# One page in sixteen moves from GpSimd's gathers to ScalarE's requests in the compression of a paged cache

### What does this kernel compute?

```python
def nsa_compress(rows, pe, w1, w2):
    B, L, G, D = rows.shape
    r = CMP_LEN // CMP_STRIDE                 # 32 // 16
    n_chunk = L // CMP_STRIDE
    n_cmp = n_chunk - r + 1
    ch = rows[:, :n_chunk * CMP_STRIDE].reshape(B, n_chunk, CMP_STRIDE, G, D)
    blk = jnp.concatenate([ch[:, j:j + n_cmp] for j in range(r)], axis=2)
    blk = blk + pe[:, None, :].astype(blk.dtype)
    flat = jnp.swapaxes(blk, 2, 3).reshape(B, n_cmp, G, CMP_LEN * D)
    return jax.nn.silu(flat @ w1) @ w2

# a sample's rows are the pages that its page table names
def gather_pages(pool, page_table):
    g = pool[page_table]
    return g.reshape((g.shape[0], g.shape[1] * g.shape[2]) + g.shape[3:])
```

### Which lines change?

Of the eight pages of an even round, GpSimd takes four instead of five, SyncE two as before (other ones), ScalarE two instead of one. Odd rounds stay as they are.

```diff
-    SHARES = ((range(0, 5), range(5, 7), range(7, 8)), (range(0, 4), range(4, 6), range(6, 8)))
+    SHARES = ((range(0, 4), range(4, 6), range(6, 8)), (range(0, 4), range(4, 6), range(6, 8)))
```

### Where does the old version spend its time?

How to read it: one execution, slowest core, us unless ns; L and a number is a source line. 1 busy time by engine, 2 the same in 40 slices (tenths; PEclk the granted TensorE clock), 3 DMA queues, 4 the chain that set the end, 5 groups by cost and what they waited for, 6 DMA issues and landing times. The chain is left out here.

```text
span 3156.8 us, 60062 instructions
## 1 busy us (share of the span) xinstructions
PE 2745.2 (87%) x20509; PEld 1796.9 (57%) x20509; DVE 1696.2 (54%) x4124; ACT 836.5 (26%) x2117; POOL 772.7 (24%) x998
## 2 busy tenths in 40 slices
PE   7899996999977999868588598899888869999887
PEld 3344455888866666536355344566466646666533
DVE  3443234998855666534355484543466745555523
ACT  1000000111116665622043211000355524444311
POOL 0000005777730000020356351000111123333100
PEclk9999996999998999968688798999899979999989
DMA  4455686666523222446589664343322059999562
GB/s 175 149 204 168 218 267 197 184 182 179 181 78 103 75 79 61 118 130 243 167 305 305 215 216 164 116 141 102 106 65 65 28 153 365 358 364 356 190 229 80
DMA packets 343783, 558.71 MB, mean 177 GB/s; under 512 B 82766, under 2 KB 227188, under 8 KB 339897
## 3 DMA queue, kind: packets, MB, share of 16 engines
q1 hardware_dynamic: 231928, 323.17, 31.4%
q0 software_dynamic: 56672, 180.62, 17.0%
q10 hardware_dynamic: 54884, 51.09, 5.0%
HBM read 492.93 MB, written 118.25 MB: 194 GB/s over the span
## 5 line engine op out<-in xcount | busy, mean ns | idle before, releaser
L1504 POOL DMA_INDIRECT cmp_pairs<-in_cache_nsa,early_rows x288 | 319.1, 1108 | 315.2 <-POOLq L147 227.7
L1546 PE MATMUL PS<-cmp_xT,early 128*128 128x256 f32 (+1 forms) x1088 | 258.8, 395 | 41.9 <-DVE cmp_xT L1580 41.6
L1580 DVE STREAM_TRANSPOSE cmp_xT<-cmp_pairs 128x2048 f32<-128x2048 f32 x65 | 238.2, 3703 | 41.0 <-DMA cmp_pairs<-in_cache_nsa,early_rows 31.8
L1546 PEld LDWEIGHTS PS<-cmp_xT,early 128*128 128x128 f32 x1088 | 211.7, 205 | 72.8 <-issue 46.1
L2238 POOL DMA_DIRECT2D s_fox_kv<-in_cache_fox x256 | 137.7, 538 | 256.1 <-PE PS L2522 205.5
L1237 DVE CUSTOM_DVE_ANT_0 pa_S<-PS,pa_tb 128x128 f32<-128x128 f32 (+3 forms) x352 | 134.5, 421 | 86.5 <-PE PS L1111 41.4
L1333 ACT ACTIVATE pa_S<-pa_S,pa_st 128x63 f32<-128x63 f32 (+8 forms) x288 | 155.9, 544 | 26.6 <-DVE pa_st L1260 26.5
L2238 POOL DMA_DIRECT2D s_sel_kv<-in_cache_nsa x256 | 137.6, 537 | 90.1 <-issue 66.8
L2487 PE MATMUL PS<-ident,s_fox_kv 128*128 128x128 f32 x1024 | 139.6, 280 | 5.4 <-PEq L2260 2.9
L1670 ACT ACTIVATE cmp_late<-PS,cmp_pb 128x256 f32<-128x256 f32 (+1 forms) x34 | 15.5, 456 | 474.8 <-DMA cmp_pairs<-in_cache_nsa 452.4
L2437 DVE COPY s_fox_kT<-PS 128x512 f32<-128x512 f32 x128 | 88.5, 691 | 89.0 <-PE PS L2487 89.0
(11 more groups left out here) (536 smaller groups left out, 5373.0 us busy)
## 6 DMA issues: line engine op xcount, KB each, us to landing
s_fox_kv<-in_cache_fox POOLq DMA_DIRECT2D x256, 256.0 KB, 6.9
s_fox_kv<-in_cache_fox SPq DMA_DIRECT2D x256, 256.0 KB, 7.3
s_sel_kv<-in_cache_nsa POOLq DMA_DIRECT2D x256, 128.0 KB, 4.9
s_sel_kv<-in_cache_nsa SPq DMA_DIRECT2D x256, 128.0 KB, 4.8
out_dil_sample<-in_cache_dil_w SPq DMA_DIRECT2D x8, 4088.0 KB
cmp_pairs<-in_cache_nsa SPq DMA_DIRECT2D x512, 32.0 KB
HE<-even_o ACTq DMA_DIRECT2D x56, 256.0 KB
cmp_pairs<-in_cache_nsa ACTq DMA_DIRECT2D x384, 32.0 KB
```

Source lines behind the costliest of these rows:

```text
L1504: nc.gpsimd.indirect_dma_start(pairs[:, x, y], None, halves_of, bass.IndirectOffsetOnAxis(E.early_rows[:, at:at + 1], 0)).then_inc(gathere ...
L1546: last = nc.tensor.matmul(dst, weight, src, start=(l == 0), stop=(l == 7))
L1580: V.transpose(dst, pairs[:, n % SLOTS]).then_inc(turned, 1)
```

### What were the times without the change?

| what | value |
|---|---|
| time, median of 3 runs | 3166.73 us (3164.6 to 3168.08) |
| the profiled execution | 3158.48 us, its span 3156.8 us |
| whole span: TensorE matmul / VectorE / ScalarE / GpSimd busy | 87% / 54% / 26% / 24% |
| compression: first gather of GpSimd / last | 494.11 us / 901.38 us |
| compression: last Silu of ScalarE (L1655) | 934.29 us |
| first instruction of the next stage | 939.88 us |
| 600 to 650 us: TensorE matmul / VectorE / ScalarE / GpSimd busy | 50.00 / 47.43 / 6.89 / 39.02 us |
| 700 to 750 us: the same | 44.00 / 40.24 / 5.22 / 39.33 us |

### Did it help?

Run time went up by 1.1%.

The changed kernel took 3198.82 us (median of four runs, 3191.15 to 3202.97), the kernel before 3165.66 us (four runs, 3155.98 to 3168.08). The ratio is 1.0109, 95% interval 1.0092 to 1.0127: slower by 33 us.

A forecast was written before the change was run, and what follows sets the result against it. GpSimd's gathers (25.4 us per unit) paced compression before, ScalarE's program (27.6) after. Start 14 us later, 13.5 units in 373 us and five last halves put the last Silu at 989 instead of 934; less overlap, 50 us: 3217, range 3190 to 3236.

The forecast's parts named there:

- GpSimd bounded the stage before: Compression stage: 288 gathers without a pause make 406 us, 25.4 us per unit; sixteen gathers would need 22.5 us.
- ScalarE had no room: ScalarE's in-order program: a unit takes 22.9 us, then about 27.6 with eight more requests (4.0 us) and two page numbers (0.7).
- How it reaches TensorE: Activations behind ScalarE's requests release VectorE late, which holds up the transposes and so TensorE; no separate size given.
- The start: Start of compression: 48 requests instead of 36 before the first activation, 8.3 us, then some 5.5 us more: 14 us.
- the tail: End of compression: five last halves of about 11.3 us bring the last Silu to 989 us instead of 934.
- overlap: Some of the later last Silu should overlap, so 50 us were taken as the stage's loss.
- The way to the other side: ScalarE's gap is a shrinking wait for transposed slots; TensorE sets some 22.5 us per unit, 3142 us; faster 0.08.

### Why was the prediction right, and where a size was off?

**The cause.** The extra page made ScalarE's in-order program the slowest of the stage: a unit of 32 cached pages takes it 27.4 us (it was 22.9, inside a stage that GpSimd paced at about 25.4), because 24 page requests became 32 and six page numbers eight. It is shown from two sides. With ScalarE's extra page taken from SyncE, and GpSimd left at nine gathers of sixteen, the kernel took 1.0122 times the time of before (the change: 1.0109). With the change in place but ScalarE's page-number reads done once for the whole stage, so that only some 6 us per unit left its program, it took 3136 us, 62 us less than the change and 35 less than the kernel before, timed beside it at 3171 us; the next stage started 69 us earlier than in the change.

**GpSimd bounded the stage before.** The forecast worked this out as 288 gathers with 0.30 us between them, 406 us of a 447 us stage. Right: with one page in sixteen left out from the ninth round of eight pages on, the time fell from 3171 to 3134 us and TensorE was busy 250.00 of 250 us. That the bytes left out were not the reason is shown by the run with page numbers read once, which moved them all and took 3136 us.

**ScalarE had no room.** The forecast read it from a stretch in which nothing kept ScalarE waiting, although its engine counted as busy for 6.89 of 50 us there: issuing requests and reading page numbers are not counted. It put the new unit at 27.6 us. Measured 27.4: the two request groups grew from 12.1 to 16.2 us (forecast 4.0 more), the read of page numbers from 5.7 to 6.6 us in the units compared (forecast 0.7 more; the read varies by about 1 us from unit to unit). Over 13.5 units that is 369.4 us, where 373 were forecast.

**How it reaches TensorE.** As forecast, through VectorE: its additions for cached units waited 58.5 us for ScalarE's bias step, where they had not waited for it before, and TensorE 35.1 us for the Silu. GpSimd, now ahead, spent 49.0 us waiting for free slots.

**The start.** Forecast 14 us later, measured 13.7: the second Silu of the prompt moved from 545.24 to 558.89 us.

**The term that was mis-sized is the tail.** The forecast let five last halves of about 11.3 us follow the last half that has requests, 56 us, which gave a last Silu at 989 us, 55 us later than before; it took 5 us off for overlap. Measured 47.2 us, and 975.5 us: the first of the five Silus came only 2.4 us after the one before it, since TensorE had worked on that half while ScalarE was still issuing (its products ended at 928.8 us, the Silu before began at 928.29). Four halves of 11.2 us and these 2.4 are the tail. In the kernel before, where GpSimd gathered until 901.38 us, the same part took 61.9 us. The 5 us taken off for overlap were thus too few. The forecast of 50 us more stands against 41.2 us in the two profiles and 33 us between the medians (the profiled execution of the kernel before was 7 us below its median), and the 3217 us against 3199, inside the range.

**The way to the other side did not come.** It held the gap ahead of ScalarE's requests to be a wait for transposed slots which would shrink, with 3142 us if it did. The gap did not shrink (6.6 us, it was 5.7), and vanished to 0.1 us as soon as no page number was read: it is the read. The trace shows two address reads (median 0.87 us) and two loads of four numbers each (median 1.86 us) in it per unit. The Trainium skill, page "Runtime: NRT & Kernel Launch", section "Instruction fetch mechanics", gives a register load from memory about 200 ns per register. By that figure the eight numbers of a unit would be an estimated 1.6 us; their two loads alone took 3.7 us here, more than twice as much, and the measurement decides.

**Nor was there a free queue.** With the page given to SyncE, whose program has no activations at all, the kernel took 1.0117 times the time of before: SyncE needed 27.6 us for the 40 requests and ten page numbers of a unit, where it had needed 22.8 for 32 and eight, and VectorE waited 71.3 us for pages, the last of them SyncE's. The Trainium skill, page "DMA: Bandwidth & Descriptors", section "Issuing engines are not separate DMA queues", says that starting DMAs from several engines only saves the sequencers' issue time, and calls that time usually small beside the DMA itself. The first fits these runs, the second does not hold here: the DMA engines were busy 0.55 of the time from 600 to 850 us in the changed kernel and 0.69 with the page numbers read once, so they had room, and the issue time of one engine set the pace of the stage.

### What carries over to other kernels?

Before work is moved to an engine with a low busy share, follow its program through one steady period: DMA issues, register reads and semaphores are not counted as busy, and an engine at 10% can be full (24.43 of 250 us for ScalarE in the changed kernel). When three engines share a supply and all stand within a few us of each other per period (22.8, 22.9 and 25.4 us per unit here), moving one piece between them only changes which one is the slowest; gain comes from making a piece cheaper. Here it was the page-number read of 6 us per unit: leaving it out, with the gathers relieved, was worth 62 us. That is a bound and not yet a gain, as the run requested the first unit's pages for all units. In a sum over a pipeline, the drain behind the slow engine starts with what the others have already finished.

### What did the runs show of the hardware that was not expected?

Reading eight page numbers from the page table into registers held ScalarE for 6.6 us, as long as about 13 requests of 0.5 us, and nothing in the profile counts it as busy. The time grows with the numbers in one load: in single units, loads of two and four numbers took 1.02 and 2.00 us (ScalarE, kernel before), loads of four and six 1.77 and 2.66 us (SyncE, with the page given to it). And TensorE lost more than it idled: after a wait of 2.98 us for a Silu, 24 matmuls took 7.09 us where they take 5.40 us without a wait, as TensorE's rows of the changed kernel show:

```profile
671.02 1.07 PE L1526 MATMUL PS<-early_w,cmp_hid 128*128 128x64 f32 x8 [2.98 <-ACT cmp_hid L1655]
671.93 7.09 PE L1546 MATMUL PS<-cmp_xT,early 128*128 128x256 f32 x24
...
684.87 5.40 PE L1546 MATMUL PS<-cmp_xT,early 128*128 128x256 f32 x24
```

The granted clock (the mean over a stretch, 1.00 for 2.4 GHz and 0.50 for 1.2 GHz) was 0.75 over the slow 24 (671.93 to 678.85 us) and 1.00 over the later ones (684.87 to 690.11 us). It was 0.94 from 600 to 850 us in the changed kernel, 0.97 before, and 1.00 in the two runs in which TensorE never paused. How much of the 33 us hangs on the clock was not separated; with ScalarE as the pace it need not be any.
